# Moving 32 of a sample tile's expert slots from the prompt's attention to its merge

## The edit

`phase_merge` gets `first`, the number of slots that were worked ahead of it, and works the others. Before, 8 slots are worked with each of the attention's eight tiles, 64 in all, and 64 in the merge. After, it is 4 slots with each tile, 32 in all, and 96 in the merge: four stages of a slot at each of its 48 places, where it was 2.67. In the attention only the first of a head's two places holds a stage: four dots in heads 0 to 3, one gelu behind head 3, four adds in heads 4 to 7.

```diff
-        PER = 8
+        PER = 4
...
-                        if bg and g in (1, 5):
-                            bg.gelu(act, hidden(i, g - 1), 4)
+                        if bg and g == PER - 1:
+                            bg.gelu(act, hidden(i, 0), PER)
...
                 def hide(i, place):

-                    if not bg:
+                    if not bg or place % 2:
                         return
-                    four, stage, n = place // 8 * 4, place // 4 % 2, place % 4
-                    if stage == 0:
-                        bg.dot_of(dve, hidden(i, four + n))
+                    if place < 2 * PER:
+                        bg.dot_of(dve, hidden(i, place // 2))
                     else:
-                        bg.add_of(dve, hidden(i, four + n), 4)
+                        bg.add_of(dve, hidden(i, place // 2 - PER), PER)
...
     with Hiding(sample, 1) as hidden:
         attend(prompt, hidden)
-        merge(prompt, hidden, SLOTS // 2)
+        merge(prompt, hidden, SLOTS // 4)
```

## What the kernel has to compute

```python
h = rmsnorm(x, g_mix)
x = x + W_out(sig(gA) * W_oA(window_attention) + sig(gB) * W_oB(dense_attention))
h = rmsnorm(x, g_ffn)
# 128 picked experts for each token: idx, g
act = gelu(einsum('chkd,cd->chk', expert_u[idx], h))
x = x + einsum('chk,chkd->cd', g * act, expert_v[idx])
y = rmsnorm(x, g_final)
```

## Baseline

| what | value |
|---|---|
| time, median of 3 runs | 5012.74 us (5011.81 to 5013.63) |
| the profiled execution's own time | 5001.98 us |
| its span in the profile | 5000.1 us |
| TensorE matmul busy | 3122.3 us (62%) |
| VectorE busy | 3330.4 us (67%) |
| ScalarE busy | 1038.2 us (21%) |
| GpSimd busy | 1739.2 us (35%) |
| mean DMA rate | 314 GB/s |

### Profiler output for the unedited kernel

How to read it: one execution, slowest core, us unless ns; L and a number is a source line. 1 busy time by engine, 2 the same in 40 slices (tenths; PEclk the granted TensorE clock), 3 DMA queues, 4 the chain that set the end, 5 groups by cost and what they waited for, 6 DMA issues and landing times.

```text
span 5000.1 us, 72176 instructions
## 1 busy us (share of the span) xinstructions
PE 3122.3 (62%) x27052; PEld 1792.1 (36%) x27052; DVE 3330.4 (67%) x7712; ACT 1038.2 (21%) x2821; POOL 1739.2 (35%) x1393
## 2 busy tenths in 40 slices
PE   7676388885999979964545544455455455454433
PEld 6545366664777744441212212122122122121000
DVE  4416777876888845548876767767667677677554
ACT  3311111211555521111121121121111211211111
POOL 0200033222444223314444444444444444444443
PEclk9888699987999989985756656556566566565555
DMA  6143288987444376679999999999999999999998
GB/s 236 62 156 116 89 329 323 338 304 272 160 173 175 136 284 250 237 274 384 387 402 398 396 402 394 391 404 388 393 402 391 399 397 394 397 399 385 399 399 334
DMA packets 281851, 1568.76 MB, mean 314 GB/s; under 512 B 28064, under 2 KB 48032, under 8 KB 112928
## 3 DMA queue, kind: packets, MB, share of 16 engines
q0 software_dynamic: 184320, 1342.26, 68.3%
q1 hardware_dynamic: 97184, 221.90, 12.0%
HBM read 1510.52 MB, written 53.53 MB: 313 GB/s over the span
## 4 chain that ended last, share of the span: by engine, by line
DMA 32%; PE 7%; issue 7%; DVE 5%; POOL 4%; ACT 2%; POOLq 0%; DVEq 0%; SPq 0%; ACTq 0%
DMA prompt_exp_ring<-in_experts_dram,prompt_exp_idx 29%; PE prompt_exp_acc L1913 6%; POOL prompt_exp_ring L1566 4%; DVE prompt_exp_junk L1811 3%; DMA prompt_exp_ring<-in_experts_dram,prompt_exp_idx_all 3%; ACT prompt_exp_diag L1643 2%; PE prompt_exp_qp L1874 1%; DVE prompt_exp_pos L1690 0%; DVE prompt_exp_best L1686 0%; DMA prompt_exp_wq<-in_w_query_dram 0%; DVE prompt_exp_dot L1811 0%; DVE prompt_exp_crest L1695 0%; DVE prompt_exp_cand L1710 0%; DVE prompt_exp_topi L1690 0%; ACT prompt_exp_ge L1637 0%
## 5 line engine op out<-in xcount | busy, mean ns | idle before, releaser
L1913 PE MATMUL prompt_exp_acc<-prompt_exp_ring,prompt_exp_diag 32*32 32x512 f32 x16384 | 944.8, 951 | 1391.5 <-ACT prompt_exp_diag L1643 1391.2
L1811 DVE CUSTOM_DVE_ANT_0 prompt_exp_junk<-prompt_exp_ring,prompt_exp_h_now 128x1024 bf16<-128x1024 f32 x1024 | 1246.1, 1228 | 703.4 <-DMA prompt_exp_ring<-in_experts_dram,prompt_exp_idx 663.1
L1566 POOL DMA_INDIRECT prompt_exp_ring<-in_experts_dram,prompt_exp_idx x896 | 1033.5, 1153 | 1364.5 <-PE prompt_exp_acc L1913 1197.7
L1913 PEld LDWEIGHTS prompt_exp_acc<-prompt_exp_ring,prompt_exp_diag 32*32 32x32 f32 x16384 | 170.4, 128 | 1950.7 <-issue 1948.1
L1637 ACT ACTIVATE prompt_exp_ge<-prompt_exp_dot 128x2 f32<-128x2 f32 x512 | 104.2, 203 | 2287.6 <-DVE prompt_exp_dot L1811 2287.5
L144 POOL DMA_INDIRECT bg_ring<-in_experts_dram,bg_idx x128 | 168.5, 1317 | 689.1 <-DVE bg_acc L180 387.7
L1874 PEld LDWEIGHTS prompt_exp_qp<-prompt_exp_hT,prompt_exp_wq 128*128 128x128 f32 x2048 | 312.6, 242 | 141.8 <-issue 138.9
L283 POOL DMA_INDIRECT sample_hid_ring<-in_experts_dram,sample_hid_idx x128 | 147.5, 1152 | 552.6 <-DVE sample_hid_acc L313 529.6
L1874 PE MATMUL prompt_exp_qp<-prompt_exp_hT,prompt_exp_wq 128*128 128x128 f32 x2048 | 335.7, 333 | 2.8 <-DMA prompt_exp_wq<-in_w_query_dram 2.5
L296 DVE CUSTOM_DVE_ANT_0 sample_hid_junk<-sample_hid_ring,sample_hid_h 128x1024 bf16<-128x1024 f32 x128 | 199.6, 1560 | 163.3 <-DMA sample_hid_ring<-in_experts_dram,sample_hid_idx 153.7
L699 PE MATMUL prompt_proj_acc<-prompt_proj_w_hi,prompt_proj_hT_hi 128*128 128x512 f32 x640 | 264.2, 413 | 6.3 <-ACT prompt_proj_w_hi L594 6.3
(11 more groups left out here) (345 smaller groups left out, 5060.8 us busy)
## 6 DMA issues: line engine op xcount, KB each, us to landing
sample_proj_w<-in_w_all_dram SPq DMA_DIRECT2D x10, 2048.0 KB, 8.8
prompt_proj_w<-in_w_all_dram SPq DMA_DIRECT2D x10, 2048.0 KB, 15.9
proj_dram<-prompt_proj_stage SPq DMA_DIRECT2D x80, 256.0 KB, 5.9
prompt_exp_ring<-in_experts_dram,prompt_exp_idx POOLq DMA_INDIRECT x896, 8.9
sample_exp_wq<-in_w_query_dram SPq DMA_DIRECT2D x4, 2048.0 KB, 17.7
prompt_att_q<-proj_dram SPq DMA_DIRECT2D x16, 512.0 KB, 6.4
mixed_dram<-prompt_att_OT SPq DMA_DIRECT2D x8, 1024.0 KB, 4.9
prompt_mrg_mixT<-mixed_dram SPq DMA_DIRECT2D x8, 1024.0 KB, 7.7
```

The lines of the kernel that those rows point to most:

```text
L1566: nc.gpsimd.indirect_dma_start(out=ring[:, s % RING, :], out_offset=None, in_=experts, in_offset=bass.IndirectOffsetOnAxis(ap=column(s), a ...
L1811: nc.vector.tensor_tensor_reduce(out=junk[:, s % 2, :], in0=ring[:, s % RING, 0:D], in1=h_now[:], scale=1.0, scalar=0.0, op0=ALU.mult, op1 ...
L1913: last = nc.tensor.matmul(acc[at:at + Q, rows, :], diag[k, (g - 1) % 2, c, :], ring[k, s % RING, D + half * 512:D + half * 512 + 512], sta ...
```

## Forecast, written ahead of the run

The prediction took VectorE to bound the merge, through a loop in a ring of five rows. From 5012.7 us, 134 us more in the merge and 18 us less in the attention gave about 5128 us, between 5060 and 5170.

## Timing with the edit

Slower: a run takes 2.9% more time than it did.

| | before | after |
|---|---|---|
| time, median of 4 runs | 5012.64 us | 5154.36 us (5152.38 to 5167.60) |
| ratio, 95% interval | | 1.0288 (1.0270 to 1.0306) |
| the profiled execution's own time | 5001.98 us | 5167.60 us |
| its span | 5000.1 us | 5165.6 us |
| the prompt's attention, from the load of its second tile's queries to the issue of its last store | 1237.3 to 1784.5: 547.2 us | 1234.7 to 1764.4: 529.7 us |

What follows compares the result with a forecast made beforehand.

Steps and rivals of the forecast that it cites:

- VectorE paces the merge, by a loop: Prompt's merge: VectorE bounds it; a dot needs the row an earlier add freed, so a pair takes at least 9.4 us.
- The attention gives back about half of TensorE's idle time, 18 us: Prompt's attention: about 80 us of VectorE work go, at most 36 us can come back, 18 us estimated.
- Gathers do hold VectorE up there, against the forecast: Prompt's attention: the forecast claimed gathers never hold VectorE up in that stage; no size of its own.
- A pair costs 10.9 us: Prompt's merge: about 46 pairs after the first gated product, 10.9 us each, end near 2317 us: 134 us more.
- the forecast's own floor of 9.4 us for a trip: Prompt's merge: least time for a pair, 6.9 us from add to dot plus 1.2 and 1.3 us.
- The other side: Attention regains all 80 us; added merge slots fill gather waits, 65 us more; kernel near 4998 us; faster by over 0.2%: 0.04.

## Review

### Why the prediction had the direction and the mechanism right and one size too small

The main cause: in the merge the second sample tile's slots go through a ring of five places, and a pair of slots costs one trip round it, about 11 us, of which only some 5 us are the pair's own dots and adds. In one such trip of the changed kernel 7.15 us pass from the end of the add that frees a place to the dot that needs it, then 1.2 us for that dot, 1.4 us for the merge's own product and sum, 0.2 us for the weights and 1.3 us for the next add. The change raised the pairs from 32 to 48, and the merge grew by 161.2 us, from 411.5 to 572.7 us. The attention returned 17.5 us, though some 80 us of VectorE work left it. Measured in all: 5012.64 to 5154.36 us. The forecast was 5128 us.

- *VectorE paces the merge, by a loop: add, gather into the freed place, dot, next add.* Right, and shown. With only the order changed, so that the adds stand right behind their own dots and a place is freed earlier, the same 96 slots took 418.1 us and the kernel 5002.25 us. With a sixth place and the old order it took 5021.6 us, with four places 5291.8 us. Neither a limit on the rate of gathers nor the amount of VectorE's work could give these.
- *The attention gives back about half of TensorE's idle time, 18 us.* Right in size: 17.5 us by the traces. With the attention's part of the change alone the kernel took 4996.46 us, about 20 us less than before. TensorE was already busy 93% of that stage and became 95% busy, and of the 81 us of work that VectorE lost in 500 us, 78 us became waits for TensorE. The half itself was a guess without a working, so that it came this close is partly luck. Gathers do hold VectorE up there, against the forecast, but only once, for 5.3 us.
- *A pair costs 10.9 us, between the 9.4 us of gather, dot and add and 11.3 us; so 134 us more.* This is the term that was too small: 161.2 us. From the first gated product at 1791.4 us to the end of the last residual sum at 2325.5 us, 46 pairs took 11.6 us each, more than the top of that range. The ordinary trip was sized well: of 30 trips in a row (1904.3 to 2245.1 us) 25 took 10.7 us in the mean, the merge's own work included. What the 10.9 us had no room for are the long trips. The other five of these 30, one in a tile, lie beside the loads of a later tile's inputs and took 14.5 us each, which makes 11.4 us a pair. The merge's first two took 14.5 and 21.4 us; in the second the gather stood on GpSimd behind the addition of the bias, which was waiting for its load. Above an ordinary trip these seven come to some 33 us, which is the 0.7 us a pair that the forecast lacked. The kernel before had shown such trips, as the average of 11.7 us a pair holds them; less some 0.4 us, as the merge's own work is spread over more pairs, that average gives 11.3 us, the top of the range. The forecast took 10.9 us, between that and a single undisturbed trip, without a working. The 134 us could also have been seen to be low: they are 8.4 us for each of the 16 added pairs, under the forecast's own floor of 9.4 us for a trip. Measured, it was 10.1 us.
- *The other side: the 80 us come back in the attention, and the added slots fill the merge's gather waits.* Neither happened. The waits were not free room: VectorE's instructions run in program order, so what stands behind a waiting dot waits with it. In the changed kernel a gated product had both its inputs by 2043.15 us and began at 2054.63 us, behind such a dot. With 32 more slots the waits were 4.9 us a pair where they had been 4.8.

In the changed kernel the median of a gather from issue to landing was 6.2 us, the least 5.3 us and the most 13.1 us; a slot's rows are 1 MB. The Trainium skill's page "DMA: Bandwidth & Descriptors", section "Anatomy of one DMA — SWDGE (gpsimd) path", puts a transfer issued from GpSimd at roughly 2.0 us and its bytes at 436 GB/s, which for 1 MB would be about 4.4 us, an estimate from that page. The trace does not agree, and the measured number decides.

### What to carry to other kernels

When work is fed through a ring of buffers, write down the trip: from the operation that frees a place, through the issue and the transfer, to the operation that needs the row, and on through everything that stands in program order ahead of the next release. If that trip is longer than the work in it, each further item costs a whole trip, and a wait inside it is no room for more work. Before moving work between stages, try to shorten the trip by order: an earlier release moved the merge from 573 to 418 us with the same five places.

### What the runs showed of the hardware beyond that

A VectorE instruction that reads both its inputs from SBUF and starts beside GpSimd's addition of the bias is drawn out past the end of that addition. With six places one dot took 5.45 us where the median is 1.22 us, and it ended 1.1 us after the addition (timelines of VectorE and GpSimd):

```profile
2002.52 5.45 DVE L296 CUSTOM_DVE_ANT_0 sample_hid_junk<-sample_hid_ring,sample_hid_h 128x1024 bf16<-128x1024 f32 x1 [1.08 <-DMA sample_hid_ring<-in_experts_dram,sample_hid_idx]
```
```profile
2002.37 4.51 POOL L1268 TENSOR_TENSOR prompt_mrg_gate<-prompt_mrg_gate,prompt_mrg_bias 128x2048 f32<-128x2048 f32 x1
```

A gated product, which has one input in PSUM, is not held up. In the kernel before one took its usual 0.69 us in the middle of such an addition (1834.44 to 1839.78 us), and the sum behind it, with both inputs in SBUF, took 4.26 us where the median is 0.69 us and ended 0.55 us after the addition (timeline of VectorE):

```profile
1835.35 0.69 DVE L1324 TENSOR_TENSOR prompt_mrg_part<-prompt_mrg_Y,prompt_mrg_gate 128x512 f32<-128x512 f32 x1
1836.07 4.26 DVE L1330 TENSOR_TENSOR prompt_mrg_merged<-prompt_mrg_part 128x512 f32<-128x512 f32 x1
```

The Trainium skill's page "SBUF — State Buffer", section "SBUF: two separate sides", states that a VectorE instruction with two SBUF inputs and a GpSimd instruction that reads SBUF take a shared pair of ports one after the other, the later one blocked for the whole of the earlier. The trace agrees: 2002.37 + 4.51 is 2006.88, and the dot with six places, which reads a row and the tile's vectors from SBUF, ended at 2007.97. In the changed kernel the same addition (2002.95 to 2007.47) lay mostly in a wait of VectorE for its row, and the dot that began at 2006.46 took 2.09 us. So with six places, where most of the waits for gathers went, a part of this cost came into the open: the merge's dots took 1483 ns in the mean, where it was 1295.
